# Softmax weights scaled in place by VectorE and turned by TensorE's transposing form, in place of a product with a diagonal matrix

## The chip, the cores and the metric

The kernel runs on one core of one Trainium2 chip. The core has TensorE (PE, with its weight loads shown as PEld), VectorE (DVE), ScalarE (ACT), GpSimd (POOL) and SyncE (SP, which issues the DMAs here). The metric is device time in microseconds of one execution, the median of three runs.

## The reference, cut to what matters

The program is a block of two mixer layers followed by a third block of another design; batch 1, 512 tokens, model width 1024. Nearly all of it is feed-forward and projection products. Two places compute a softmax attention:

- the latent attention of each of the two first layers: 4 heads, causal, scores of 96 dimensions (64 and 32 rotated), values of 64;
- the sparse attention of the last block: 8 heads of 64 dimensions, with a bias and a mask added to the scores.

Both are, for one head and one block of 128 queries:

```
s  = q @ k.T * scale + mask_or_bias        # 128 queries x keys
pr = softmax(s, axis=-1)
o  = pr @ v
```

## The kernel before, in words

`PairAttention` (L2592) is the common part, `LatentAttention` (L2712) and `SparseAttention` (L3525) are the two uses. A unit n is a pair of heads g and a query block t of 0 to 3; its scores are (t+1)*128 keys wide for each of the two heads, since later keys are masked. The latent attention has 8 units in each layer, the sparse one 16.

All engines run the same loop over steps n, each with its own part of several units, and only semaphores hold them together:

- TensorE in step n (`tensor`, L2650): the scores of unit n+1 (`score`, which waits for the exponentials of unit n-1), then it turns the weights of unit n-3 (`turn`, L2622), then it multiplies the turned weights of unit n-4 with the values (`weigh`, L2632).
- VectorE in step n (`vector`, L2660): the mask or bias is added to the scores of unit n, their maximum is taken over keys, and the shift -scale*max goes to ScalarE; then the reciprocals of the sums of unit n-1 are taken (two numbers per query).
- ScalarE in step n (`scalar`, L2684): the exponentials of unit n with their sums, then (sparse attention only) the two diagonal matrices of unit n-1, then the turned weights of unit n-3 are copied from PSUM.
- GpSimd: in the latent attention it makes the two diagonal matrices of unit n (`diagonals`, L2672); in the sparse attention it adds bias and mask for a later unit (L3544), held back by the shift of the unit two before, and some products of another branch (L3593, L3596).

A diagonal matrix is the 128x128 identity times the reciprocal of each row, 1/sum. `turn` multiplies a 128x128 block p of the exponentials with it, as p.T @ diag: that turns the block and divides by the sum in one product. The two heads have a PSUM bank each for the turned weights, so turning unit n waits until ScalarE has copied unit n-1.

The ring of weights p holds five units, and VectorE and ScalarE wait for the turning of the unit that used a place before.

In the latent stage (`latent_attention`, L2969) another piece of work is interleaved on all engines, one chunk c of eight in a step: GpSimd squares a chunk (L2902), TensorE sums it over dimensions (`norm`, L2954), ScalarE takes Ln and Exp (L2959, L2960), VectorE scales the chunk (`vector_norm`, L2965). VectorE has it last in its step, after the reciprocals; TensorE has it after `weigh`; ScalarE has it after the PSUM copies.

A stage ends with all engines meeting; then the next stage starts, so an attention's last unit ends on the path to the end of the program.

Of the kernel before, what the change touches and what calls it, by code (L numbers as in the profile page):

```python
# [24 lines left out]
ALU = mybir.AluOpType  # L25
ACT = mybir.ActivationFunctionType
AX_X = mybir.AxisListType.X

P = 128
S = 512  # L30
# [81 lines left out]
def repeat(ap, axis, n):  # L112

    wide = ap.unsqueeze(axis)
    shape = list(wide.shape)
    shape[axis] = n
    return wide.broadcast_to(shape)


def at_least(eng, sem, value):  # L120

    if not isinstance(value, int) or value > 0:
        eng.wait_ge(sem, value)
# [145 lines left out]
class Turner:  # L269
# [3 lines left out]
    names = ["turned", "turned_taken"]  # L273
# [60 lines left out]
class SplitHalves:  # L334


    names = ["x_rounded", "x_ready"]
# [2254 lines left out]
class PairAttention:  # L2592
# [2 lines left out]

    names = ["scored", "dve_step", "added_ready", "max_ready", "exp_ready", "sum_inverted", "diag_ready", "turned", "pt_ready",
             "o_done", "o_taken"]
    LAG, DIMS = 3, 64  # L2600
    pool_diagonals = False
    AFTER, RING = LAG + 1, LAG + 2

    def __init__(self, nc, ctx, name, pairs, scale, const, outputs):
        sb = lambda n, *s: ctx.enter_context(nc.sbuf_tensor(f"{name}_{n}", [P, *s], F32))
        bank = lambda n, *s: ctx.enter_context(nc.psum_tensor(f"{name}_{n}", [P, *s], F32))
        self.units = [(g, t) for g in range(pairs) for t in range(NT)]
        self.count, self.pairs, self.scale, self.ident = len(self.units), pairs, scale, const["ident"]
        self.steps = self.count + self.AFTER
        self.p, self.pt, self.diag = sb("p", self.RING, 2, S), sb("pt", 2, 2, S), sb("diag", self.RING, 2, P)  # L2610
        self.top, self.shift, self.total, self.inverse = (sb(n, self.RING, 2) for n in ("top", "shift", "total", "inverse"))
        self.ps = [bank(f"s{j}", 2, S) for j in range(2)]
        self.pr, self.po = [bank(f"t{j}", S) for j in range(2)], [bank(f"o{j}", S) for j in range(outputs)]

    def signals(self, *sems):
        (self.scored, self.dve_step, self.added_ready, self.max_ready, self.exp_ready, self.inverted, self.diag_ready,
         self.turned, self.pt_ready, self.o_done, self.o_taken) = sems

    def width(self, n):
# [1 line left out]

    def turn(self, pe, n):  # L2622
        slot = n % self.RING
        pe.wait_ge(self.diag_ready, 2 * (n + 1))
        for a in range(2):
            at_least(pe, self.pt_ready, 2 * (n - 1) + a + 1)
            for s in range(self.units[n][1] + 1):
                mm = pe.matmul(self.pr[a][:, s * P:(s + 1) * P], self.p[:, slot, a, s * P:(s + 1) * P], self.diag[:, slot, a, :],
                               start=True, stop=True)
            mm.then_inc(self.turned, 1)  # L2630

    def weigh(self, pe, n):  # L2632
# [27 lines left out]
    def vector(self, dve, n, own):  # L2660
# [6 lines left out]
        if 0 < n <= self.count:  # L2667
            slot = (n - 1) % self.RING
            dve.wait_ge(self.exp_ready, 2 * n)
            dve.reciprocal(self.inverse[:, slot, :], self.total[:, slot, :]).then_inc(self.inverted, 1)  # L2670

    def diagonals(self, pool, n):  # L2672
        slot = n % self.RING
        pool.wait_ge(self.inverted, n + 1)
        at_least(pool, self.turned, 2 * (n - self.RING + 1))
        for a in range(2):
            pool.tensor_scalar(self.diag[:, slot, a, :], self.ident, self.inverse[:, slot, a:a + 1], None, ALU.mult)\
                .then_inc(self.diag_ready, 1)

    def take_out(self, act, g):  # L2680
        act.wait_ge(self.o_done, NT * (g + 1))
# [2 lines left out]
    def scalar(self, act, n):  # L2684
        if n < self.count:
            w, slot = self.width(n), n % self.RING
            act.wait_ge(self.max_ready, n + 1)
            at_least(act, self.turned, 2 * (n - self.RING + 1))
            for a in range(2):
                act.activation(self.p[:, slot, a, 0:w], self.exponents(n, a), ACT.Exp, bias=self.shift[:, slot, a:a + 1],  # L2690
                               scale=self.scale, accum_out=self.total[:, slot, a:a + 1]).then_inc(self.exp_ready, 1)
        if 0 < n <= self.count and not self.pool_diagonals:
            slot = (n - 1) % self.RING
            act.wait_ge(self.inverted, n)
            for a in range(2):
                act.activation(self.diag[:, slot, a, :], self.ident, ACT.Copy, scale=self.inverse[:, slot, a:a + 1])\
                    .then_inc(self.diag_ready, 1)
        done = n - self.LAG - 2
        if done >= 0 and self.units[done][1] == NT - 1:
            self.take_out(act, self.units[done][0])  # L2700
        if 0 <= n - self.LAG < self.count:
            k = n - self.LAG
            for a in range(2):
                act.wait_ge(self.turned, 2 * k + a + 1)
                at_least(act, self.o_done, k - 1)
                act.activation(self.pt[:, k % 2, a, 0:self.width(k)], self.pr[a][:, 0:self.width(k)], ACT.Copy)\
                    .then_inc(self.pt_ready, 1)
        if n == self.steps - 1:
            self.take_out(act, self.pairs - 1)


class LatentAttention(PairAttention):  # L2712

    pool_diagonals = True

    def __init__(self, nc, ctx, name, m, const):
        PairAttention.__init__(self, nc, ctx, name, MH // 2, float(MQ) ** -0.5, const, 1)
# [251 lines left out]
def latent_attention(nc, name, m, const, dram):  # L2969


    with ExitStack() as ctx:
        att = LatentAttention(nc, ctx, name, m, const)
        spare = ctx.enter_context(nc.psum_tensor(f"{name}_norms", [P, S], F32))
        prep = LatentPreparation(m, const, att.p[:, :, :, :].rearrange("p n a s -> p (n a) s"), [bank[:, :] for bank in att.pr],
                                 *([ps[:, j, :] for j in range(2)] for ps in att.ps))
        gates = DeltaGates(nc, ctx, name, m, const, spare[:, :])
        chunks = 2 * GC
        with stage(nc, name, ["act_step", *prep.names, *gates.names, *att.names]) as (block, act_step, *sems):
            at = len(prep.names)  # L2980
            prep.signals(*sems[:at])
            gates.signals(*sems[at:at + len(gates.names)])
            att.signals(*sems[at + len(gates.names):])

            @block.sync
            def _(sp):
                prep.sync(sp, dram)

            @block.gpsimd
            def _(pool):  # L2990
                prep.squares(pool)
                prep.share(pool)
                pool.wait_ge(prep.shared, MH)
                for c in range(2):
                    gates.square(pool, c)
                for n in range(att.count):
                    if n + 2 < chunks:
                        gates.square(pool, n + 2)
                    att.diagonals(pool, n)

            @block.tensor
            def _(pe):
                prep.norms(pe)
                gates.sums(pe)
                prep.products(pe)
                gates.norm(pe, 0)
                prep.wait_all(pe)
                for n in range(att.steps):
                    att.tensor(pe, n)
                    if n + 1 < chunks:  # L3010
                        gates.norm(pe, n + 1)

            @block.scalar
            def _(act):
                own = Counted(act, act_step)
                act.preload_act_table_set(EXP_LN)
                gates.scalar_begin(act, own)
                prep.scalar_norms(act, own)
                gates.scalar_exps(act)
                prep.scalar_copies(act)  # L3020
                gates.scalar_norm(act, own, 0)
                for n in range(att.steps):
                    att.scalar(act, n)
                    if n + 1 < chunks:
                        gates.scalar_norm(act, own, n + 1)

            @block.vector
            def _(dve):
                own = Counted(dve, att.dve_step)
                gates.vector_begin(dve, own)  # L3030
                prep.clear(dve)
                gates.vector_gates(dve, own)
                prep.rotate_key(dve, own)
                prep.vector_norms(dve)
                gates.vector_end(dve)
                prep.rotate_queries(dve, own)
                prep.vector_keys(dve)
                for n in range(att.steps):
                    att.vector(dve, n, own)
                    if n < chunks:  # L3040
                        gates.vector_norm(dve, n)
# [903 lines left out]
```

## Time and profile before

| | us |
|---|---|
| median of 3 runs | 3485.35 (3482.27 to 3491.32) |
| the profiled execution | 3496.79 |
| its span, first to last instruction | 3494.9 |
| first latent attention, from its first scores | 584.3 to 620.8 |
| second latent attention, from its first scores | 1800.6 to 1835.5 |
| sparse attention | 3000.9 to 3059.8 |

The times of instructions in the rows below are microseconds from the start of the span. A group of instructions has a line of the kernel, an engine, an operation, the tile written and the tiles read; behind it stand busy time, the mean duration of one in ns, and what ended the idle time just before. A fp32 product of TensorE appears as two pairs of weight load and product in the trace, so a unit's turning of (t+1) blocks of two heads shows as 4(t+1) pairs. PEclk is the granted clock as a share of full speed, 1.00 is 2.4 GHz and 0.50 is 1.2 GHz.

### The profile page before, as it was taken

Reading aid. Unit: us, or ns where it says so; the run is one execution under the profiler, and the core shown is the slowest. Engines: PE = TensorE matmul, PEld = TensorE weight load, DVE = VectorE, ACT = ScalarE, POOL = GpSimd, SP = SyncE. Lnnn points to the kernel's source line nnn. Section 1 sums busy time; section 2 is a strip of 40 time slices with the busy share of each in tenths; the row PEclk is TensorE's granted clock in tenths of the full one; section 3 lists DMA queues with packets and bytes.
Section 4 is the critical chain, followed back from the end, with each engine's and each line's share of the span. In section 5 each row is a group of like instructions: output and inputs, shape, how many; then the busy total and the mean of one; then the engine's idle time right before and its main releaser. Section 6 shows DMA issues by size and latency. Waiting matters only on the chain. (4 is left out here: it accounts for less than half of the span.)

```text
span 3494.9 us, 59574 instructions
## 1 busy us (share of the span) xinstructions
PE 3304.6 (95%) x24514; PEld 2823.9 (81%) x24514; DVE 2335.3 (67%) x3196; ACT 1581.2 (45%) x2553; POOL 482.8 (14%) x399
## 2 busy tenths in 40 slices
PE   8999999899999999999998999999999989989998
PEld 8998775777998789986767789986899856669986
DVE  7877475448885488764845488755887258758852
ACT  5552435235552355524352365524655254645541
POOL 0003113540003000031135300030000100300001
PEclk9999999999999999999999999999999999999999
DMA  4235220012335223352200123342333222122331
GB/s 158 99 134 188 74 67 32 4 50 85 109 125 171 78 98 109 131 179 78 67 26 4 50 97 109 133 157 74 127 109 111 82 68 73 43 84 85 109 108 61
DMA packets 81589, 327.38 MB, mean 94 GB/s; under 512 B 11904, under 2 KB 11904, under 8 KB 65832
## 3 DMA queue, kind: packets, MB, share of 16 engines
q1 hardware_dynamic: 81320, 323.57, 27.4%
q8 instruction: 196, 3.21, 0.4%
q14 instruction: 73, 0.60, 0.1%
HBM read 321.15 MB, written 4.74 MB: 93 GB/s over the span
## 5 line engine op out<-in xcount | busy, mean ns | idle before, releaser
L236 DVE TENSOR_TENSOR w_low<-w_raw,w_high 128x1024 fp32r<-128x1024 f32 (+1 forms) x241 | 340.6, 1414 | 441.3 <-ACT w_high L228 440.4
L228 ACT ACTIVATE w_high<-w_raw 128x1024 fp32r<-128x1024 f32 (+1 forms) x241 | 284.7, 1183 | 526.1 <-PE ffa_ps L254 170.6
L834 DVE TENSOR_TENSOR w_low<-w_raw,w_high 128x1024 fp32r<-128x1024 f32 (+1 forms) x186 | 220.8, 1187 | 20.0 <-ACT w_high L713 10.6
L713 ACT ACTIVATE w_high<-w_raw 128x1024 fp32r<-128x1024 f32 (+1 forms) x186 | 190.3, 1023 | 3.1 <-PE ffa_ps L254 1.6
L252 PE MATMUL mix_proj_ps<-mix_x_high,w_high 128*128 128x512 f32 x416 | 169.7, 408 | 13.0 <-DVE mix_x_low L401 12.8
L254 PE MATMUL mix_proj_ps<-mix_x_high,w_low 128*128 128x512 f32 x416 | 166.1, 399 | 0.0
L253 PE MATMUL mix_proj_ps<-mix_x_low,w_high 128*128 128x512 f32 x416 | 166.0, 399 | 0.0
L252 PE MATMUL ffa_ps<-ffa_hid_high,w_high 128*128 128x512 f32 x352 | 140.9, 400 | 0.6 <-DVE w_low L236 0.6
L252 PE MATMUL b_f_ps<-b_f_hid_high,w_high 128*128 128x512 f32 x352 | 139.5, 396 | 0.6 <-DVE w_low L236 0.6
L254 PE MATMUL b_f_ps<-b_f_hid_high,w_low 128*128 128x512 f32 x352 | 139.2, 395 | 0.0
L253 PE MATMUL b_f_ps<-b_f_hid_low,w_high 128*128 128x512 f32 x352 | 139.2, 395 | 0.0
L254 PE MATMUL ffa_ps<-ffa_hid_high,w_low 128*128 128x512 f32 x352 | 139.0, 395 | 0.0
L253 PE MATMUL ffa_ps<-ffa_hid_low,w_high 128*128 128x512 f32 x352 | 138.9, 394 | 0.0
L596 PE MATMUL ffa_ps<-ffa_x_high,w_high 128*128 128x256 f32 x480 | 135.5, 282 | 0.1
L597 PE MATMUL ffa_ps<-ffa_x_low,w_high 128*128 128x256 f32 x480 | 135.6, 282 | 0.0
L598 PE MATMUL ffa_ps<-ffa_x_high,w_low 128*128 128x256 f32 x480 | 135.0, 281 | 0.0
L596 PE MATMUL b_f_ps<-b_f_x_high,w_high 128*128 128x256 f32 x480 | 134.9, 281 | 0.0
L597 PE MATMUL b_f_ps<-b_f_x_low,w_high 128*128 128x256 f32 x480 | 134.7, 281 | 0.0
L598 PE MATMUL b_f_ps<-b_f_x_high,w_low 128*128 128x256 f32 x480 | 134.7, 281 | 0.0
L252 PEld LDWEIGHTS mix_proj_ps<-mix_x_high,w_high 128*128 128x128 f32 x416 | 79.5, 191 | 41.9 <-issue 20.8
L254 PEld LDWEIGHTS mix_proj_ps<-mix_x_high,w_low 128*128 128x128 f32 x416 | 79.4, 191 | 18.9
L253 PEld LDWEIGHTS mix_proj_ps<-mix_x_low,w_high 128*128 128x128 f32 x416 | 79.7, 192 | 16.8
(748 smaller groups left out, 10954.8 us busy)
## 6 DMA issues: line engine op xcount, KB each, us to landing
ffa_quarters<-in_ffa_seven SPq DMA_DIRECT2D x40, 1024.0 KB, 4.9
ffb_quarters<-in_ffb_seven SPq DMA_DIRECT2D x40, 1024.0 KB, 4.8
b_f_quarters<-in_ffn_seven SPq DMA_DIRECT2D x40, 1024.0 KB, 5.0
w_raw<-in_mix_in SPq DMA_DIRECT2D x77, 512.0 KB, 3.5
w_raw<-in_ffa_out SPq DMA_DIRECT2D x32, 704.0 KB, 5.5
w_raw<-in_ffb_out SPq DMA_DIRECT2D x32, 704.0 KB, 5.3
w_raw<-in_ffn_out SPq DMA_DIRECT2D x32, 704.0 KB, 4.1
ffa_ada_raw<-in_w_ada SPq DMA_DIRECT2D x80, 256.0 KB, 3.0
```

What stands on the lines that cost most here:

```text
L228: act.activation(self.high[:, self.place(n, 0, kt)], self.raw[:, n % SLOTS, :kt * P], ACT.Copy).then_inc(self.rounded, 1)
L236: dve.tensor_tensor(self.low[:, whole], self.raw[:, n % SLOTS, :kt * P], self.high[:, whole].bitcast(F32), ALU.subtract).then_inc(self.spl ...
L252: pe.matmul(out, w_high, x_high[:, k0 + k, :], start=start and place == 0, stop=False)
L253: pe.matmul(out, w_high, x_low[:, k0 + k, :], start=False, stop=False)
L254: mm = pe.matmul(out, w_low, x_high[:, k0 + k, :], start=False, stop=stop and place == kt - 1)
L596: pe.matmul(out, high, x_high, start=start and k == 0, stop=False, skip_group_check=True)
L597: pe.matmul(out, high, x_low, start=False, stop=False, skip_group_check=True)
L598: mm = pe.matmul(out, low, x_high, start=False, stop=k == KH - 1, skip_group_check=True)
L713: act.activation(ops.split(group, r)[0], ops.source(group, r), ACT.Copy).then_inc(part_rounded, 1)
L834: dve.tensor_tensor(low, ops.source(group, r), high.bitcast(F32), ALU.subtract).then_inc(part_split, 1)
```

## The change

The diagonal matrices are gone, with their buffer, the instructions that made them on ScalarE and on GpSimd, and the semaphore `diag_ready`. VectorE, after the reciprocals of unit n-1, waits for its own reciprocals and multiplies the unit's exponentials by them in place: one instruction over both heads, 2*(t+1)*128 elements in each of 128 partitions, the second operand being the two reciprocals of each query repeated along the keys. It signals `scaled`. TensorE's `turn` waits for `scaled` and calls the transposing form with the identity in place of the product with the diagonal.

```diff
     def turn(self, pe, n):
         slot = n % self.RING
-        pe.wait_ge(self.diag_ready, 2 * (n + 1))
+        pe.wait_ge(self.scaled, n + 1)
         for a in range(2):
             at_least(pe, self.pt_ready, 2 * (n - 1) + a + 1)
             for s in range(self.units[n][1] + 1):
-                mm = pe.matmul(self.pr[a][:, s * P:(s + 1) * P], self.p[:, slot, a, s * P:(s + 1) * P], self.diag[:, slot, a, :],
-                               start=True, stop=True)
+                mm = pe.transpose(self.pr[a][:, s * P:(s + 1) * P], self.p[:, slot, a, s * P:(s + 1) * P], self.ident)
             mm.then_inc(self.turned, 1)
...
             dve.wait_ge(self.exp_ready, 2 * n)
             dve.reciprocal(self.inverse[:, slot, :], self.total[:, slot, :]).then_inc(self.inverted, 1)
+            dve.wait_ge(self.inverted, n)
+            weights = self.p[:, slot, :, 0:self.width(n - 1)]
+            dve.tensor_tensor(weights, weights, repeat(self.inverse[:, slot, :], 2, self.width(n - 1)), ALU.mult)\
+                .then_inc(self.scaled, 1)
-
-    def diagonals(self, pool, n):
-        slot = n % self.RING
-        pool.wait_ge(self.inverted, n + 1)
-        at_least(pool, self.turned, 2 * (n - self.RING + 1))
-        for a in range(2):
-            pool.tensor_scalar(self.diag[:, slot, a, :], self.ident, self.inverse[:, slot, a:a + 1], None, ALU.mult)\
-                .then_inc(self.diag_ready, 1)
...
-        if 0 < n <= self.count and not self.pool_diagonals:
-            slot = (n - 1) % self.RING
-            act.wait_ge(self.inverted, n)
-            for a in range(2):
-                act.activation(self.diag[:, slot, a, :], self.ident, ACT.Copy, scale=self.inverse[:, slot, a:a + 1])\
-                    .then_inc(self.diag_ready, 1)
...
                 for n in range(att.count):
                     if n + 2 < chunks:
                         gates.square(pool, n + 2)
-                    att.diagonals(pool, n)
```

## Rows read from the trace of the kernel before

**Rows 1.** The page's first part: busy time and share of the span of each engine.
```profile
PE 3304.6 (95%) x24514; PEld 2823.9 (81%) x24514; DVE 2335.3 (67%) x3196; ACT 1581.2 (45%) x2553; POOL 482.8 (14%) x399
```

**Rows 2.** Windows: length, busy PE, PEld, DVE, ACT, POOL, then PEclk, DMA.
```profile
3024.68:3035.67 10.99, 10.99 (x98) 8.06 (x96) 9.77 (x17) 10.21 (x33) 10.53 (x8) 1.00 0.01 2
3035.67:3046.66 10.99, 10.99 (x98) 8.07 (x96) 9.20 (x18) 10.04 (x33) 7.83 (x6) 1.00 0.01 2
...
584.30:609.60 25.30, 24.19 (x130) 15.02 (x130) 16.46 (x39) 19.07 (x52) 14.76 (x19) 1.00 0.00 1
609.60:621.00 11.40, 8.94 (x77) 7.64 (x76) 0.81 (x2) 5.61 (x14) 1.18 (x2) 0.85 0.01 1
```

**Rows 3.** Waits, 3024.68 to 3046.66, then 595 to 609.6: total, times, longest.
```profile
DVE b_att_p L3551 <- PE b_att_s L3535: 2.1, 5, 0.9
...
DVE gdn L2965 <- ACT mix_sq L2960: 7.1, 4, 2.8
```

**Rows 4.** Groups of instructions in the sparse attention, 3001 to 3060.
```profile
L2628 PE MATMUL b_att_t<-b_att_diag,b_att_p 128*128 128x128 f32 x160 | 24.0, 301 | 0.0
...
L3551 DVE TENSOR_TENSOR b_att_p<-b_att_s,b_att_added 128x256 f32<-128x256 f32 (+3 forms) x16 | 13.2, 823 | 10.1 <-PE b_att_s L3535 8.3 <-POOL b_att_added L3544 1.5
L2665 DVE TENSOR_REDUCE b_att_top<-b_att_p 128x2 f32<-128x256 f32 (+3 forms) x16 | 13.1, 820 | 0.6
...
L2696 ACT ACTIVATE b_att_diag<-squares,b_att_inverse 128x128 f32<-128x128 f32 x32 | 10.9, 387 | 0.0
...
L2666 DVE TENSOR_SCALAR b_att_shift<-b_att_top 128x2 f32<-128x2 f32 x16 | 7.2, 447 | 0.6
```

**Rows 5.** DVE groups by shape, 3020 to 3048; then a broadcast multiply (line view).
```profile
L2666 DVE TENSOR_SCALAR b_att_shift<-b_att_top 128x2 f32<-128x2 f32 x10 | 5.5, 553 | 0.3
L3551 DVE TENSOR_TENSOR b_att_p<-b_att_s,b_att_added 128x1024 f32<-128x1024 f32 x3 | 3.7, 1225 | 1.9 <-PE b_att_s L3535 1.8
...
L3551 DVE TENSOR_TENSOR b_att_p<-b_att_s,b_att_added 128x768 f32<-128x768 f32 x2 | 1.9, 958 | 0.1
...
L3551 DVE TENSOR_TENSOR b_att_p<-b_att_s,b_att_added 128x512 f32<-128x512 f32 x2 | 1.4, 691 | 1.1 <-PE b_att_s L3535 1.1
...
L3551 DVE TENSOR_TENSOR b_att_p<-b_att_s,b_att_added 128x256 f32<-128x256 f32 x2 | 0.8, 425 | 0.8 <-PE b_att_s L3535 0.8
...
L2418 DVE TENSOR_TENSOR mix_gc_kv<-mix_gc_free,decay x8: 681/692/692, 626.9 to 1864.8; 128x512 f32<-128x512 f32 x8
```

**Rows 6.** Timeline (start, length), PEld: eight transposing loads, then eight loads of `turn`.
```profile
627.00 0.91 PEld L2138 LDWEIGHTS mix_gc_py<-squares,gdn 128*128 128x128 f32 x8
...
3027.40 0.97 PEld L2628 LDWEIGHTS b_att_t<-b_att_diag,b_att_p 128*128 128x128 f32 x8 [0.33 <-issue]
```

**Rows 7.** Timeline of the sparse attention: a shift beside a GpSimd product.
```profile
3026.00 1.26 POOL L3593 TENSOR_TENSOR b_heads_out<-b_heads_out,b_gate 128x512 f32<-128x512 f32 x1
...
3026.13 1.16 DVE L2666 TENSOR_SCALAR b_att_shift<-b_att_top 128x2 f32<-128x2 f32 x1
```

**Rows 8.** Timeline of the first latent attention's early units.
```profile
588.19 1.38 POOL L2677 TENSOR_SCALAR mix_ma_diag<-squares,mix_ma_inverse 128x128 f32<-128x128 f32 x2 [4.11 <-DVE mix_ma_inverse L2670]
...
588.28 0.82 DVE L2965 SCALAR_TENSOR_TENSOR gdn<-gdn,mix_sq 128x512 f32<-128x512 f32 x1 [0.18 <-ACT mix_sq L2960]
...
590.90 0.81 DVE L2965 SCALAR_TENSOR_TENSOR gdn<-gdn,mix_sq 128x512 f32<-128x512 f32 x1 [0.20 <-ACT mix_sq L2960]
...
593.53 0.69 DVE L2965 SCALAR_TENSOR_TENSOR gdn<-gdn,mix_sq 128x512 f32<-128x512 f32 x1
...
595.05 1.13 PE L2722 MATMUL mix_ma_s<-mix_km,mix_qm 128*128 128x256 f32 x4 [0.32 <-ACT mix_ma_p L2690]
```

**Rows 9.** Windows of PE (length, busy, PEclk, DMA), and a timeline row of 1845.
```profile
1846.00:1850.00 4.00, 4.00 (x90) 0.68 0.02 6
...
3014.00:3018.00 4.00, 4.00 (x18) 0.50 0.01 2
3018.00:3022.00 4.00, 4.00 (x27) 0.83 0.00 0
...
1845.54 1.97 PE L2149 MATMUL mix_gc_free<-squares,mix_gc_wide 128*128 128x128 f32 x8 [2.66 <-POOL mix_gc_wide L2371]
```

More of the change, by code:

```diff
@@ L2592 @@
 class PairAttention:
-    names = ["scored", "dve_step", "added_ready", "max_ready", "exp_ready", "sum_inverted", "diag_ready", "turned", "pt_ready",
+    names = ["scored", "dve_step", "added_ready", "max_ready", "exp_ready", "sum_inverted", "scaled", "turned", "pt_ready",
              "o_done", "o_taken"]
     LAG, DIMS = 3, 64
-    pool_diagonals = False
     AFTER, RING = LAG + 1, LAG + 2
@@ L2609, in __init__ @@
         self.steps = self.count + self.AFTER
-        self.p, self.pt, self.diag = sb("p", self.RING, 2, S), sb("pt", 2, 2, S), sb("diag", self.RING, 2, P)
+        self.p, self.pt = sb("p", self.RING, 2, S), sb("pt", 2, 2, S)
         self.top, self.shift, self.total, self.inverse = (sb(n, self.RING, 2) for n in ("top", "shift", "total", "inverse"))
@@ L2615, in signals @@
     def signals(self, *sems):
-        (self.scored, self.dve_step, self.added_ready, self.max_ready, self.exp_ready, self.inverted, self.diag_ready,
+        (self.scored, self.dve_step, self.added_ready, self.max_ready, self.exp_ready, self.inverted, self.scaled,
          self.turned, self.pt_ready, self.o_done, self.o_taken) = sems
@@ L2712 @@
 class LatentAttention(PairAttention):
-    pool_diagonals = True
     def __init__(self, nc, ctx, name, m, const):
```

## The prediction

> **What bounds the kernel now.** I read the page's first part, then the timeline of the three attention stages, then windows and waits inside them. TensorE is busy 95% of the span [rows 1], but the change lives in about 36, 35 and 59 us of it, 130 us or 4%: nothing outside is touched. So the question is which engine sets the pace in those stages.
>
> In the sparse attention the four units of a pair of heads repeat every 10.99 us once the stage is up to speed. In two such stretches TensorE is busy all 10.99 us, ScalarE 10.0 to 10.2, VectorE 9.2 to 9.8, GpSimd 7.8 to 10.5 [rows 2]. So TensorE paces and the others are close behind; what little room VectorE has, 2.1 us in both stretches, it spends waiting for scores [rows 3]. Before 3020 the stage runs at another pace: the clock is at 0.50 [rows 9], and of VectorE's 8.3 us of waiting for scores [rows 4] all but the 2.1 us lies before 3022.5.
>
> In the latent attention VectorE waits in the first steps only 0.18 and 0.20 us for ScalarE's chunk and then not at all [rows 8], while from 595 on its four waits of that kind come to 7.1 us [rows 3]. So the first units are paced by VectorE and ScalarE together, the later ones by TensorE, which is busy 24.19 of 25.30 us [rows 2]. The last 11.40 us are a chain of turning, copying and weighing, with VectorE busy for 0.81 us [rows 2].
>
> **What goes.** ScalarE loses 32 diagonals of 387 ns, 10.9 us, in the sparse stage [rows 4]. GpSimd loses 16 of some 0.6 to 0.7 us per latent layer (one pair is the 1.38 us of [rows 8]). Neither paces a steady stretch, so I take nothing for them on the path; ScalarE would then hold 10.1 - 10.9/4 = 7.4 of 10.99 us. The gain is bounded by about 1 us in each stage, where a PSUM copy of an early unit stands behind two diagonals (2 x 0.387 us) and TensorE's next turning behind that copy.
>
> **What TensorE's other form costs.** The trace has transposes of the same shape elsewhere: eight loads in 0.91 us against eight of `turn` in 0.97 [rows 6]. A lone load is 0.14 and 0.19 us there, so the spacing is (0.91-0.14)/7 = 0.110 and (0.97-0.19)/7 = 0.111 us: the same pace, in the same number of pairs. With 160 pairs in the sparse stage [rows 4] and 80 in each latent one that is 320 x 0.001 = 0.3 us. If the shorter first load shows on each of the 32 units it is another 32 x 0.05 = 1.6 us. I take 0, bounds -2 and 0. The Trainium skill, "Perfetto Trace Analysis", section Transposes, asks for the transposing form since it skips arithmetic; these rows show no time in that.
>
> **What VectorE gains in work.** One multiply per unit over 256, 512, 768 or 1024 elements. The nearest rows are the bias additions of the same shapes, 425, 691, 958 and 1225 ns; a multiply by a repeated operand of 512 elements took 692 ns, so repetition costs nothing [rows 5]. That is 3.30 us for four units (13.2/4 by [rows 4]): 13.2 us in the sparse stage, 6.6 in each latent one. Behind the multiply on VectorE stand the next unit's addition and maximum, for which ScalarE's exponentials wait, and for these TensorE's scores two units later. The wait for its own reciprocal is a few hundredths of a us.
>
> *Sparse stage.* In the two steady stretches VectorE would hold 9.77 + 3.30 = 13.1 and 9.20 + 3.30 = 12.5 us of 10.99: at face value 2.1 + 1.5 = 3.6 us too much. But part of its busy time is standing still. The shift is 128x2 elements, 0.17 us undisturbed, yet 16 of them took 7.2 us [rows 4], so 7.2 - 2.7 = 4.5 us are stalls; the one at 3026.13 ends at 3027.29, just as the GpSimd product beside it ends at 3027.26 [rows 7]. The stall lasts to a fixed end. If a multiply pushes the shift later, the stall shrinks by as much. From 3020 on ten shifts took 5.5 us [rows 5], of which 5.5 - 10 x 0.17 = 3.8 us are stalls; without them the surplus becomes 3.6 - 3.8, about nothing. Against this, a VectorE operation with two SBUF inputs beside GpSimd took 0.82 in place of 0.69 us [rows 8], 1.19 times; on two groups that is 2 x 0.6 = 1.2 us, and some shifts will meet other GpSimd work. I take +1.5 us, bounds -1 and +5. In the units before 3020 the multiplies fit under the waits for scores: 0. At the end of the stage the last multiply is done long before its block is turned, since other products and three units stand ahead of it on TensorE.
>
> The Trainium skill, "GPSIMD Engine Reference", section "1. Specifications", says that GpSimd's SBUF interfaces are shared with VectorE instructions in a two-port mode or with two SBUF inputs. By that the new multiply, unlike the addition from PSUM, would contend; the 0.82 us row agrees that it is slowed, and disagrees with a wait until GpSimd is done.
>
> *Latent stages.* The multiplies of units 0, 1, 2 (0.42, 0.69, 0.96 us) come in steps with 0.18, 0.20 and 0 us of room [rows 8]. The first delays the next unit by 0.42 - 0.18 = 0.24, less 0.13 since GpSimd's diagonals no longer slow the chunk beside them; the second by 0.69 - 0.20 - 0.12 = 0.37. So the exponentials of unit 3 are late by 0.11 + 0.37, about 0.5, with the own waits 0.6 us; TensorE's scores at 595.05 wait for exactly these [rows 8], and from there TensorE is busy without a gap, so that 0.6 us stays. The third multiply falls on unit 4, whose exponentials ScalarE reaches over 1 us after its shift. Later multiplies fit into the 7.1 us. Bounds: 0, and 0.42 + 0.69 + 0.96 - 0.38 = 1.7 us. The second layer's stage starts with the same steps at the same distances. For both: +1.2, bounds 0 and 3.4.
>
> **Sum.** 0 (TensorE) + 1.5 (sparse) + 1.2 (latent) = +2.7 us. Against the profiled execution: 3496.79 to 3499.5. That execution lies 11.4 us above the median, outside the stages in question as far as the rows tell, so I put the same +2.7 on the median: 3488 us.
>
> **Rivals.**
>
> *Transposing lets the clock fall (slower).* `turn` is 5.5 of TensorE's 11 busy us in a steady group. If the transposing form doesn't count as work for whatever grants the clock, the sparse stage starts at 0.50 as now [rows 9] and stays there. The stretch from 3024.68 to 3059.8 is 35 us at full speed; at half it takes at most 35 more, and since copies and other waits don't double, some 10 to 30; I price it at +18, with the +2.7 above: 3506. For it: the stage already sits at 0.50 through a stretch in which TensorE was busy 4.00 of 4.00 us [rows 9]. Against: at 1845.54 eight transposing pairs take 1.97 us at half speed and the clock is back within the window that follows, 0.68 on average [rows 9], though they were half of TensorE's work until then. It decides if PEclk is below 1.00 after 3025. The Trainium skill, "TensorE: Matmul & The Clock Gate", section "Part 4: PE-mode transpose", says that transposes do not count as busy in the same way; the row at 1845.54 speaks against it without settling it. Chance 0.12.
>
> *VectorE becomes the bound.* The stalls stay as they are and GpSimd, busy 10.53 of 10.99 us in one group [rows 2], is slowed too: +5 in the sparse stage, +3.4 in the latent ones, 3494. For it: at most 1.2 and 1.8 us of room per group. Against: the stalls' fixed ends. Chance 0.23.
>
> *The relief counts.* ScalarE free of 10.9 us, GpSimd of its diagonals, loads shorter by 1.6: -1 per stage, less -1.6, so about -4.5 with the multiplies covered: 3481. Against: TensorE paces. Chance 0.15.
>
> **How the numbers follow.** The forecast, 3488, has 0.50. 0.3% is 10.5 us, about what a measurement tells from no change: 3474.9 to 3495.8 is "same". The forecast, the relief and most of VectorE's case lie inside; the runs of before alone spread over 9 us. Slower: the clock's 0.12 and a tail of VectorE's case, 0.15. Faster by over 10.5 us has no term in the sum, 0.05 for what the rows don't show. Same 0.80. Range: 3479 (relief and spread) to 3506 (VectorE's case and the lower half of the clock's).
>
> **What would show it.** In the changed trace: no line of diagonals; multiplies of 0.42 to 1.23 us, up to a fifth longer beside GpSimd; TensorE's turning at 0.11 us per pair; a steady group of 11 to 12 us with PEclk 1.00; shifts that stall less than 4.5 us in all; the latent stages longer by about half a us before 596. It is wrong if PEclk falls in the sparse stage, if a group takes over 12.5 us, or if any stage becomes shorter by more than 2 us.

## The result, and the profile after

The changed kernel takes 3497.8 us (median of 15 runs, 3491.8 to 3504.0), the kernel before 3488.7 us (15 runs beside them): a ratio of 1.0025, interval 1.0018 to 1.0032, about 9 us more. The forecast was +2.7 us, put on a median of three runs (3485.35), 3488 in all; the time is 10 us above that and inside the range, and 3.4 of the 10 are the difference between the medians of three and of fifteen runs. But the 9 us are the rest of two larger movements of opposite sign, and the prediction sized neither of them.

The two profiled executions don't show the 9 us: 3497.0 us after stands against 3494.9 before, because stretches that no kernel here changes vary by several us from one execution to the next (the one between the two latent stages took 1173.0 to 1180.1 us in the ten traces). So everything below is compared stage by stage. A stage is counted from its first scores to the first product of what follows it. In the changed kernel these four starts (timeline, TensorE; start, length) are:

```profile
583.87 0.90 PE L2708 MATMUL mix_ma_s<-mix_km,mix_qm 128*128 128x128 f32 x5 [1.39 <-DVE mix_km L2856]
616.14 0.29 PE L2117 MATMUL mix_gc_px<-gdn 64*64 64x128 f32 x1 [0.95 <-PEq L145]
...
2988.41 0.93 PE L3520 MATMUL b_att_s<-b_k,b_q 64*128 64x128 f32 x8 [1.71 <-PEq L145]
...
3061.86 1.55 PE L1162 MATMUL b_mo_ps<-b_mo_msq,squares 128*128 128x512 f32 x3 [1.63 <-ACT b_mo_msq L1173]
```

616.14 - 583.87 = 32.27 and 3061.86 - 2988.41 = 73.45. In the same way, from one profiled execution of each kernel of this study (us; the last column is what is left of the span behind the sparse stage):

| kernel | first latent | second latent | sparse | after it |
|---|---|---|---|---|
| before | 36.70 | 35.15 | 59.86 | 434.2 |
| changed | 32.27 | 33.64 | 73.45 | 435.1 |
| latent changed only | 32.27 | 33.64 | 59.86 | 434.5 |
| sparse changed only | 36.74 | 35.16 | 73.46 | 435.2 |
| sparse: ScalarE multiplies | 32.26 | 33.63 | 57.07 | 436.2 |
| sparse: little GpSimd | 32.26 | 33.80 | 57.32 | 436.0 |
| product in place of transposing form | 35.53 | 35.54 | 73.51 | 434.2 |
| multiply reads PSUM | 32.27 | 33.78 | 74.77 | 435.7 |
| multiply in scalar form | 31.42 | 32.84 | 75.92 | 437.8 |
| best version | 31.43 | 31.42 | 57.14 | 436.1 |

The change makes the latent stages 4.4 and 1.5 us shorter and the sparse one 13.6 us longer, and about 1 us is lost behind it: +8.6. Where two kernels have the same code in a stage, their times of it agree within 0.2 us, unless TensorE's clock has a half-speed stretch there in one of them.

Line numbers are now those of the changed kernel (and, with each experiment, of its own kernel): `turn` is L2627, the multiply L2671, the shift L2664, the bias addition L3536. Busy time of the whole span, against [rows 1]: TensorE 13.5 us less, VectorE 39.6 more.

```profile
PE 3291.1 (94%) x24354; PEld 2805.4 (80%) x24354; DVE 2374.9 (68%) x3228; ACT 1570.7 (45%) x2521; POOL 465.9 (13%) x367
```

The windows that answer to [rows 2] (length, then busy PE, PEld, DVE, ACT, POOL, PEclk): two steady groups of four units, the whole first latent stage, and 3.4 us of the second.

```profile
3013.65:3029.55 15.90, 11.85 (x76) 7.26 (x76) 15.49 (x20) 7.87 (x25) 12.80 (x8) 0.79 0.00 0
3029.55:3045.45 15.90, 11.62 (x76) 6.95 (x76) 15.49 (x21) 7.86 (x25) 12.79 (x8) 0.79 0.00 1
...
583.87:616.14 32.27, 27.45 (x166) 15.96 (x167) 24.60 (x48) 23.97 (x64) 5.30 (x5) 1.00 0.00 1
...
1820.70:1824.10 3.40, 3.40 (x21) 2.49 (x20) 0.00 (x0) 1.54 (x4) 0.00 (x0) 0.50 0.02 5
```

A group, the four units of a pair of heads, takes 15.90 us in place of 10.99; VectorE is busy for 15.49 of them, TensorE for under 12. The waits of the two groups (3013.65 to 3045.45) have turned round against [rows 3]: ScalarE waits for VectorE, and TensorE for ScalarE.

```profile
ACT b_att_p L2684 <- DVE b_att_shift L2664: 16.1, 8, 2.9
PEld b_att_s L3520 <- ACT b_att_p L2684: 10.5, 8, 2.3
PE b_att_s L3520 <- ACT b_att_p L2684: 8.2, 7, 2.0
```

The groups of instructions of the sparse stage, against [rows 4]:

```profile
L2671 DVE TENSOR_TENSOR b_att_p<-b_att_p,b_att_inverse 128x256 f32<-128x256 f32 (+3 forms) x16 | 30.3, 1891 | 0.6
L3529 POOL TENSOR_TENSOR b_att_added<-b_bias,b_drop 128x256 f32<-128x256 f32 (+3 forms) x12 | 20.4, 1702 | 16.1 <-DVE b_att_shift L2664 15.9
...
L2627 PE MATMUL b_att_t<-squares,b_att_p 128*128 128x128 f32 x80 | 15.3, 326 | 2.9 <-ACT b_att_pt L2694 2.6
...
L3536 DVE TENSOR_TENSOR b_att_p<-b_att_s,b_att_added 128x256 f32<-128x256 f32 (+3 forms) x16 | 13.0, 813 | 1.6 <-POOL b_att_added L3529 1.5
L2664 DVE TENSOR_SCALAR b_att_shift<-b_att_top 128x2 f32<-128x2 f32 x16 | 3.6, 228 | 0.5
```

Two things stand out. The turning has 80 pairs, where the product with the diagonal had 160 [rows 4]. And sixteen multiplies take 30.3 us, where sixteen bias additions of the same shapes take 13.0. Of the timeline, VectorE first, GpSimd below:

```profile
3009.14 2.62 DVE L2671 TENSOR_TENSOR b_att_p<-b_att_p,b_att_inverse 128x256 f32<-128x256 f32 x1
...
3017.86 2.06 DVE L2671 TENSOR_TENSOR b_att_p<-b_att_p,b_att_inverse 128x768 f32<-128x768 f32 x1
...
3049.10 0.96 DVE L2671 TENSOR_TENSOR b_att_p<-b_att_p,b_att_inverse 128x768 f32<-128x768 f32 x1
...
3009.12 2.35 POOL L3529 TENSOR_TENSOR b_att_added<-b_bias,b_drop 128x1024 f32<-128x1024 f32 x1 [2.69 <-DVE b_att_shift L2664]
...
3017.84 1.27 POOL L3529 TENSOR_TENSOR b_att_added<-b_bias,b_drop 128x512 f32<-128x512 f32 x1 [0.42 <-DVE b_att_shift L2664]
3019.07 1.98 POOL L3578 TENSOR_TENSOR b_heads_out<-b_heads_out,b_gate 128x512 f32<-128x512 f32 x1
```

The shift releases GpSimd's next sum and, through the reciprocals, VectorE's multiply. GpSimd starts 0.02 us earlier, and the multiply of 256 elements (0.42 us by itself) ends at 3011.76, 0.29 after that sum. The one of 768 ends at 3019.92, 0.81 after; and now GpSimd's next product, 1.26 us in [rows 7], takes 1.98. Whoever comes second waits for the other's end. In this way 13 of the 16 multiplies run beside a GpSimd instruction. For the last three GpSimd has nothing left to do, and they take what was priced: the one of 768 elements at 3049.10 takes 0.96 us.

### The profile page after: what moved, and what is told of

Its sections match the earlier page's. It is cut to its first block and busy times, and to the rows that moved or that the text cites. A ratio compares the mean times of both kernels' runs of the same rounds, so it can differ in the third digit from the quotient of the medians.

```text
span 3497.0 us, 59214 instructions
## 1 busy us (share of the span) xinstructions
PE 3291.1 (94%) x24354; PEld 2805.4 (80%) x24354; DVE 2374.9 (68%) x3228; ACT 1570.7 (45%) x2521; POOL 465.9 (13%) x367
```

## The experiments

**One half at a time.** The first kernel has the change in the latent attentions alone, the second in the sparse one alone, by a switch in each class (cut from the edits against the kernel before).

```diff
     pool_diagonals = True
+    how, form = "dve", "T"
...
 class SparseAttention(PairAttention):
+
+    how, form = "diag", "T"
```

> Only the two latent attentions are changed; the sparse one stays as before. Theory T (the transposing form takes one pair of load and product per block where the fp32 product takes two, so each latent layer gets about 4.5 us shorter, and the loss is all in the sparse stage): 9 to 10 us under before, 0.997 of it, sparse stage 59.9 us as before. Rival C (the gain in the latent layers is something else, or is lost when the clock falls since transposes do not count as work): less than 5 us under before, PEclk below 1.00 between 595 and 610.

> Only the sparse attention is changed; the latent ones stay as before. Theory T: the multiply beside GpSimd's two-input additions stalls as in the changed kernel, group of four units 15.9 us, sparse stage 73 us, 13 to 19 us over before (1.004 to 1.0055). The two halves then sum to the measured net of the whole change. Rival (the two stages' changes are not independent): the loss is under 10 us.

Latent only: 3486.0 us (11 runs) against 3488.9 (28), ratio 0.9988 (0.9979 to 0.9997), by the ratio some 4 us less. Sparse only: 3499.3 (6 runs), ratio 1.0031 (1.0019 to 1.0042), some 11 us more. In the table each half gives exactly the stages that it gives in the whole change, so the halves are independent and of opposite sign. The latent gain was expected too high, since I took the first layer's 4.4 us for both; the sparse stage is as expected, its total some 2 us under the expected range, into which the upper end of the interval reaches. Of the signs of rival C the total came, under 5 us less, but not the clock: it stays at 1.00 throughout the first latent stage. That the two halves affect each other, the rival of the other kernel, is excluded by the stages.

**The latent gain.** Why 4.4 us in one layer and 1.5 in the other? The stage of before that [rows 2] shows ended with a clock of 0.85 on average; 3.4 us of it stood at half speed, while the second one ran at full speed throughout (windows, kernel before):

```profile
612.90:616.30 3.40, 3.40 (x21) 2.85 (x19) 0.00 (x0) 0.98 (x2) 0.00 (x0) 0.50 0.00 0
...
1800.64:1835.79 35.15, 31.58 (x206) 21.36 (x207) 17.27 (x40) 24.64 (x64) 15.95 (x21) 1.00 0.00 1
```

So 36.70 - 35.15 = 1.55 us is the price of the half-speed stretch. After the change the first layer has none and the second has one (1820.70 to 1824.10 above), for 33.64 - 32.27 = 1.37 us. Full speed against full speed it is 35.15 to 32.27, 2.9 us per layer. One more kernel keeps everything of the change but the form of the turning (cut from the edit against the kernel before; `block` is the same 128x128 block of p):

```diff
+                elif self.form == "T":
+                    mm = pe.transpose(self.pr[a][:, s * P:(s + 1) * P], block, self.ident)
+                else:
+                    mm = pe.matmul(self.pr[a][:, s * P:(s + 1) * P], block, self.ident, start=True, stop=True)
...
+    how, form = "dve", "M"
```

> The changed kernel with one thing put back: the scaled weights are turned by an ordinary product with the identity instead of the transposing form, in both attentions. Theory T (the fp32 product takes two pairs of load and product per block, the transposing form one, and that is the latent layers' gain): 160 pairs in the sparse turn line and 80 in each latent one again, latent stages 35 to 37 us as in the kernel before instead of 32.3 and 33.6, sparse stage 73 to 76 us since VectorE paces it there, total 13 to 17 us over before, 4 to 8 over the changed kernel. Rival R (the latent gain comes from GpSimd's and ScalarE's relief): latent stages stay at 32.3 and 33.6, total as the changed kernel.

3502.5 us (5 runs) against 3487.4 (9), ratio 1.0043 (1.0029 to 1.0057). Its first latent stage and two steady groups of its sparse stage (windows), then its instructions for the latent turning, the sparse multiply and the sparse turning:

```profile
583.10:618.63 35.53, 31.59 (x206) 21.36 (x207) 23.86 (x48) 24.80 (x64) 5.46 (x5) 1.00 0.00 1
...
3016.61:3032.52 15.91, 12.97 (x102) 8.88 (x100) 15.50 (x21) 7.87 (x25) 12.81 (x8) 0.89 0.00 1
3032.52:3048.43 15.91, 11.51 (x101) 8.14 (x99) 15.49 (x21) 7.86 (x25) 12.80 (x8) 1.00 0.01 1
```

```profile
L2640 PE MATMUL mix_ma_t<-squares,mix_ma_p 128*128 128x128 f32 x80 | 10.5, 278 | 1.6 <-ACT mix_ma_pt L2728 1.6
...
L2685 DVE TENSOR_TENSOR b_att_p<-b_att_p,b_att_inverse 128x256 f32<-128x256 f32 (+3 forms) x16 | 30.3, 1893 | 0.6
L2640 PE MATMUL b_att_t<-squares,b_att_p 128*128 128x128 f32 x160 | 24.5, 302 | 1.8 <-ACT b_att_pt L2728 1.6
```

The pairs are back, 206 matmuls in the stage in place of 166, and with them 31.59 - 27.45 = 4.1 us of TensorE, 0.10 us each, of which 35.53 - 32.27 = 3.3 are on the path. They are won behind the last shift, which comes no earlier with the transposing form (22.80 us after the start, against 22.54), where the rest of turning and weighing takes 9.47 us in place of 12.99. GpSimd's relief is the same here (5.5 us busy), and the stage is as long as before and a little more. So the latent gain is the transposing form's half number of pairs. And 35.53 - 35.15 = 0.4 us is what the multiplies cost in a latent layer, less what GpSimd's relief may give back. In the sparse stage the 80 pairs more cost nothing, 73.51 against 73.45: TensorE doesn't pace it any longer.

**The sparse loss.** The rivals were the standstill beside GpSimd, a multiply that is slow by itself, and TensorE's clock, which falls to 0.79 in the groups above. The first kernel leaves VectorE's instructions as they are in number and shape and cuts GpSimd's sum to one column per head (it leaves out the mask and all but the first two heads' bias); in the second ScalarE multiplies.

```diff
-            pool.tensor_tensor(self.added[:, n % 2, :, 0:w], bias[:, :, S - w:S],
-                               repeat(self.m.drop[:, t, 0:w], 1, 2), ALU.add).then_inc(self.added_ready, 1)
+            pool.tensor_tensor(self.added[:, n % 2, :, 0:1], bias[:, :, S - w:S - w + 1],
+                               repeat(self.m.drop[:, t, 0:1], 1, 2), ALU.add).then_inc(self.added_ready, 1)
...
-        own(dve.tensor_tensor(p[:, :, 0:w], self.ps[n % 2][:, :, 0:w], self.added[:, n % 2, :, 0:w], ALU.add))
+        own(dve.tensor_tensor(p[:, :, 0:w], self.ps[n % 2][:, :, 0:w], self.m.bias_first[:, :, S - w:S], ALU.add))
```

> The changed kernel, but GpSimd's sum of bias and mask in the sparse attention is cut to one column per head, and VectorE adds the first two heads' bias in its place for all heads: the mask and the other heads' bias are left out. VectorE's instructions are the same in number and shape. Theory T (the multiply stands still until a concurrent two-input GpSimd product ends): multiplies of 0.42, 0.69, 0.96 and 1.22 us except beside the other branch's products, some 15 us in all instead of 30.3; a group of four units 11 to 13 us in place of 15.9; sparse stage 60 to 65 us; total 3 to 10 us under before. Rival P (the multiply itself is slow, from its repeated operand or from reading and writing the same tile): 30 us, 15.9 us a group, total 9 us over before.

```profile
L2685 DVE TENSOR_TENSOR b_att_p<-b_att_p,b_att_inverse 128x256 f32<-128x256 f32 (+3 forms) x16 | 15.1, 944 | 0.6
...
3029.47 0.45 DVE L2685 TENSOR_TENSOR b_att_p<-b_att_p,b_att_inverse 128x256 f32<-128x256 f32 x1
...
3029.45 0.19 POOL L3570 TENSOR_TENSOR b_att_added<-b_bias,b_drop 128x2 f32<-128x2 f32 x1 [1.56 <-DVE b_att_shift L2677]
```

The same sixteen instructions take 15.1 us; with a GpSimd sum of 0.19 us beside it a multiply takes 0.45. (GpSimd's products of the other branch are still there; one of 1024 elements beside such a product takes 2.07 us.) The stage falls to 57.32 us (less than I expected), a group to 11.9, the time to 3484.4 (11 runs; ratio 0.9985, 0.9977 to 0.9994). So neither its form nor its writing in place makes the multiply slow.

```diff
+            for a in range(2):
+                weights = self.p[:, slot, a, 0:self.width(n - 1)]
+                act.activation(weights, weights, ACT.Copy, scale=self.inverse[:, slot, a:a + 1]).then_inc(self.scaled, 1)
```

> The latent attentions as changed; in the sparse attention the transposing form, but ScalarE multiplies the weights in place (one Copy with a scale per head) and VectorE does what it did before. Theory T (VectorE's operation with two SBUF operands waiting for GpSimd is the whole loss): sparse stage 59 to 63 us, a group of four units 11.0 to 12.0 us with ScalarE the busiest at 11 to 12, total 6 to 10 us under before. Rival C (the loss is TensorE's clock, which falls since transposes do not count): PEclk as low as in the changed kernel and sparse stage about 73 us still, total above before. Between the two: PEclk low in places while the stage is near 60 us, in which case the clock falls but costs little.

Windows of this kernel (ScalarE multiplies): a steady group, and all of the stage from 18 us after its start.

```profile
3013.35:3024.50 11.15, 8.95 (x80) 5.50 (x78) 9.74 (x17) 11.14 (x34) 10.68 (x9) 1.00 0.00 0
...
3005.40:3044.10 38.70, 31.29 (x266) 19.49 (x263) 25.20 (x44) 34.84 (x97) 21.35 (x16) 1.00 0.00 1
```

57.07 us in the stage (59 to 63 were expected); 3483.4 in all (11 runs; ratio 0.9984, 0.9975 to 0.9993), 5 to 6 us less where 6 to 10 were expected. TensorE transposes as much as in the changed kernel, and PEclk is 1.00: the form alone doesn't bring the clock down. Nor does the clock make the loss: with the product the multiplies stand still as well, and a group takes 15.91 us with PEclk at 0.89 and 1.00, where the transposing form takes 15.90 at 0.79. In the changed kernel the clock falls while TensorE is idle for 4 us of each group; why it falls less with the product, whose groups have a similar idle time, is not separated here. The group is hardly shorter than before (11.15 against 10.99), though TensorE has 2 us less to do in it: ScalarE, busy for 11.14 of the 11.15 us, took over the bound. Of the 2.8 us won in the stage, 0.9 are there by the seventh shift (18.5 us after the start, 19.3 before) and 1.7 behind the last one, where turning and weighing end on the path (12.6 us, 14.3 before). And 2.0 are lost again behind the stage (436.2 against 434.2). There a half-speed stretch, some 130 us after the stage's start, lasts 6.8 us in place of 3.4 (windows, this kernel and the kernel before):

```profile
3114.65:3121.40 6.75, 4.72 (x11) 3.27 (x12) 5.22 (x9) 6.62 (x10) 0.00 (x0) 0.50 0.93 376
...
3131.97:3135.37 3.40, 3.38 (x8) 2.20 (x9) 3.07 (x6) 3.34 (x6) 0.00 (x0) 0.50 1.00 424
```

The column "after it" of the table goes with this stretch: 434.2 to 434.5 us in the three kernels where it lasts 3.4 us, 435.1 and more in the seven where it lasts 6.8. No run changes the clock alone, so that it is the cause is argued and not shown.

**What makes the multiply stand still.** Two more kernels, one run each, are read for their durations and not for the time. In one, ScalarE leaves the exponentials in PSUM, and the multiply reads them there:

```diff
+                out = self.ps[n % 2][:, a, 0:w] if self.through_psum else self.p[:, slot, a, 0:w]
...
+            source = self.ps[(n - 1) % 2][:, :, 0:self.width(n - 1)] if self.through_psum else weights
+            dve.tensor_tensor(weights, source, repeat(self.inverse[:, slot, :], 2, self.width(n - 1)), ALU.mult)\
```

> The changed kernel, but in the sparse attention ScalarE writes the exponentials into the scores' PSUM bank and VectorE's multiply reads them there, so only its second operand (the reciprocals) and its result are in SBUF. TensorE's next scores into that bank then wait for the multiply, so the time is no measure here; the multiplies' durations are. Theory T2 (the standstill needs two SBUF operands): 16 multiplies in 13 to 15 us, 0.42, 0.69, 0.96, 1.22, like the bias additions beside the same GpSimd work. Rival S (any VectorE instruction stands still beside a two-input GpSimd sum, whatever it reads): still 25 us or more. Stage 70 to 85 us by the added wait in both.

```profile
L2676 DVE TENSOR_TENSOR b_att_p<-b_att_s,b_att_inverse 128x256 f32<-128x256 f32 (+3 forms) x16 | 13.2, 825 | 0.6
...
3025.47 0.42 DVE L2676 TENSOR_TENSOR b_att_p<-b_att_s,b_att_inverse 128x256 f32<-128x256 f32 x1
...
3025.45 2.35 POOL L3537 TENSOR_TENSOR b_att_added<-b_bias,b_drop 128x1024 f32<-128x1024 f32 x1 [1.10 <-DVE b_att_shift L2668]
```

Beside the same GpSimd sum of 2.35 us, with the same 0.02 us between the starts, the multiply of 256 takes 0.42 us in place of 2.62. The sixteen take 13.2 us. (The stage still takes 74.77 us, 3499.5 in all; now TensorE's scores wait for the multiply to free the bank, 12.0 us from 3013 to 3050.) In the other, VectorE's scalar form, which has one tensor operand, does it:

```diff
-            dve.tensor_tensor(weights, weights, repeat(self.inverse[:, slot, :], 2, self.width(n - 1)), ALU.mult)\
-                .then_inc(self.scaled, 1)
+            for a in range(2):
+                weights = self.p[:, slot, a, 0:self.width(n - 1)]
+                dve.tensor_scalar(weights, weights, self.inverse[:, slot, a:a + 1], None, ALU.mult).then_inc(self.scaled, 1)
```

> The changed kernel, but VectorE multiplies with its scalar form, one instruction per head, with the reciprocal as a scalar per partition: one SBUF tensor operand in place of two, in both attentions. Theory T2 as stated (two SBUF operands are needed for the standstill): 32 multiplies in the sparse stage in 13 to 16 us, a group of four units 11 to 13 us. Theory T3 (the shift of rows 7, scalar form with one SBUF operand, stood still as well, so what counts is that the instruction goes from SBUF to SBUF in this form): the multiplies stand still beside GpSimd too, 22 us or more, group 14 us or more.

```profile
L2672 DVE TENSOR_SCALAR b_att_p<-b_att_p,b_att_inverse 128x128 f32<-128x128 f32 (+3 forms) x32 | 32.8, 1066 | 0.6
...
3027.86 2.61 DVE L2672 TENSOR_SCALAR b_att_p<-b_att_p,b_att_inverse 128x128 f32<-128x128 f32 x2
...
3027.84 2.35 POOL L3529 TENSOR_TENSOR b_att_added<-b_bias,b_drop 128x1024 f32<-128x1024 f32 x1 [2.29 <-DVE b_att_shift L2664]
...
593.66 0.75 DVE L2672 TENSOR_SCALAR mix_ma_p<-mix_ma_p,mix_ma_inverse 128x384 f32<-128x384 f32 x2
```

The last row is of the latent stage; in the changed kernel the same unit has

```profile
593.51 0.96 DVE L2671 TENSOR_TENSOR mix_ma_p<-mix_ma_p,mix_ma_inverse 128x768 f32<-128x768 f32 x1
```

In the sparse stage the scalar form stands still all the same, 32.8 us, so "two SBUF operands" was too narrow: the scalar form from SBUF to SBUF waits too, as the shift of [rows 7] did. The Trainium skill, "SBUF — State Buffer", section "Who interferes with whom", has both as one rule: GpSimd shares a port pair with VectorE, as an exclusive lock for a whole instruction, and VectorE takes it with two SBUF inputs or in a two-port mode, which a tensor-scalar operation can enter. The traces agree beside GpSimd's sums and products of two inputs: 2.62 and 2.61 us, 0.42 from PSUM, and 1.98 in place of 1.26 us for GpSimd when it comes second. They don't beside GpSimd's scalar form [rows 8], where an operation with two SBUF inputs was held up by 0.13 us only; more on that below. In the latent stage, where little of GpSimd's work is left, the scalar form is the faster one: 2 x 384 elements in 0.75 us, against 0.96 for 768. The stage is 0.85 us shorter with it (31.42 against 32.27). How much of that comes from the multiplies themselves is open, since with the other form two scalings of chunks also stand still beside GpSimd (1.55 and 1.53 us in place of 0.69), and here none does.

**The version that these point to:** ScalarE's multiply in the sparse attention, VectorE's scalar form in the latent ones.

> The version that the runs point to: in the sparse attention ScalarE multiplies the weights in place (as in the run with ScalarE, 57.1 us there), in the latent ones VectorE multiplies with its scalar form (31.4 and 32.8 us in the run with that form, 32.3 and 33.6 with the repeated operand). Theory: the stages add up without touching each other, latent 31.4 and 32.8, sparse 57.1, 59.9 - 57.1 + 5.3 + 2.3 = 10.4 us less than before in the three stages, total 8 to 11 us under before and 17 to 20 under the changed kernel. Rival (the latent gain of the scalar form is taken back in the state chunks behind it, by the clock's half-speed stretches moving): no better than the run with ScalarE, 5 to 6 us under before.

3479.4 us (11 runs) against 3489.4 (15), ratio 0.9974 (0.9965 to 0.9983), about 9 us under the kernel before. That is also some 18 us under the changed kernel (3497.8). Against ScalarE's multiply alone (ratio 0.9984) the intervals overlap; there the gain shows in the latent stages only, 0.8 and 2.2 us. The stages add up as expected, and more, since neither latent stage has a half-speed stretch; 2 us are given back behind the sparse one.

## Why the prediction was right and wrong

*What TensorE's other form costs: failed.* The form takes one pair per block, not two. "The same pace, in the same number of pairs" rested on [rows 6], two rows of "x8" with one spacing. The spacing was right: the changed kernel's `turn` has, for eight,

```profile
3027.19 0.86 PEld L2627 LDWEIGHTS b_att_t<-squares,b_att_p 128*128 128x128 f32 x8 [0.76 <-issue]
```

(0.86 - 0.14)/7 = 0.10 us. But those eight turn eight blocks, and the eight of `turn` before turned four; the number of pairs of the transposing line was not set against its number of blocks. The term was 0 with bounds -2 and 0; it is -3.3 us per latent layer, and in the sparse stage 8 to 9 us of TensorE that nobody waits for. The rule of the Trainium skill that I weighed against it, to turn with the transposing form ("Perfetto Trace Analysis", Transposes), was right here, by these 3.3 us.

*What VectorE gains in work, sparse stage: failed.* The term was +1.5, bounds -1 and +5; it is +13.6. The price per multiply was right (13.2 us for sixteen, and 13.2 where they read PSUM). Wrong was "disagrees with a wait until GpSimd is done": I let one row, a 0.82 us operation beside GpSimd's scalar form [rows 8], outvote the shift that I had myself seen stand still until GpSimd's end [rows 7]. Four multiplies of a steady group take 2.06 + 2.07 + 2.61 + 1.25 = 8.0 us where 3.3 were priced. Of the 4.9 us by which the group grew, 4.0 go when GpSimd's sums are cut (15.90 to 11.9); the 0.9 left are VectorE's added work, priced, and what it still stands beside the other branch's products. The start is no accident either: one shift releases both engines, so they meet in 13 of 16 units.

The term for the units before 3020 was wrong too, "0", with the multiplies under the waits for scores. The seventh shift ends those units (timeline, the kernel before and the changed one):

```profile
3020.28 0.17 DVE L2666 TENSOR_SCALAR b_att_shift<-b_att_top 128x2 f32<-128x2 f32 x1
...
3013.65 0.17 DVE L2664 TENSOR_SCALAR b_att_shift<-b_att_top 128x2 f32<-128x2 f32 x1
```

It comes 25.2 us after the stage's start in place of 19.3, so 5.9 of the 13.6 us are lost there; the steady part adds 9.0, and the part behind the last shift gives back 1.3. That the shift's stalls shrink was right (its sixteen took 7.2 us before and take 3.6).

Why the operation of 0.82 us was not held up for longer is open. What its partner was matters: in the changed kernel the same operation meets a GpSimd product of two inputs and takes 1.55 us, until 0.55 us after the product's end (first pair below); before, beside GpSimd's scalar form again but begun 0.35 us after it, it took 0.69 (second pair).

```profile
594.39 1.55 DVE L2951 SCALAR_TENSOR_TENSOR gdn<-gdn,mix_sq 128x512 f32<-128x512 f32 x1
...
594.35 1.04 POOL L2888 TENSOR_TENSOR norm<-gdn 128x512 f32<-128x512 f32 x1 [1.59 <-PE mix_ma_norms L2940]
...
596.61 0.69 DVE L2965 SCALAR_TENSOR_TENSOR gdn<-gdn,mix_sq 128x512 f32<-128x512 f32 x1 [1.31 <-ACT mix_sq L2960]
...
596.26 1.51 POOL L2677 TENSOR_SCALAR mix_ma_diag<-squares,mix_ma_inverse 128x128 f32<-128x128 f32 x2
```

So the row of [rows 8] gave the price of another pair of instructions than the new one.

*Latent multiplies: right, and by the mechanism named.* +0.6 us per layer against 0.4 measured with the product: TensorE's scores that stood at 595.05 [rows 8], 10.70 us after the start, come after 11.08, and the stage ends 0.4 us later.

*What goes: right as far as it shows.* With the product, which has the same relief, no latent stage is shorter than the one of before that ran at full speed. A small gain under the price of the multiplies isn't excluded.

*The rivals.* "VectorE becomes the bound" came true in the sparse stage (VectorE busy for 15.49 of 15.90 us), but at 13.6 us and not 5, and not for its reason: the shift's stalls didn't stay, the multiplies brought their own. And it stands against a latent gain that no case had. "Transposing lets the clock fall" has its sign, PEclk below 1.00 after 3025, but not its price: the two runs named above, ScalarE's multiply and the product, show that the loss is not the clock's. "The relief counts" shows no gain.

*The sum.* All three signs named for a wrong prediction appeared: PEclk below 1.00, a group over 12.5 us, a stage shorter by more than 2. The time lies in the range by luck: -5.9 in the latent stages and +13.6 in the sparse one nearly cancel.

## What to carry to other kernels

Before moving an elementwise step to VectorE, list what GpSimd runs at that moment and who releases it: beside a GpSimd sum or product of two inputs, an instruction from SBUF to SBUF with two tensor inputs, or in the scalar form, cost nearly its own time plus the rest of GpSimd's instruction here (2.62 us in place of 0.42), while one that reads PSUM cost its own time alone (0.42). When the rows of a trace are merged, count pairs against blocks before calling two forms equal. And time a change of several places stage by stage: here one half was worth keeping and the other not.

## What the runs showed of the hardware beyond that

A half-speed stretch of 3.4 us costs 1.4 to 1.6 us in a latent stage, and which layer has it, or neither, changes with the kernel; a difference of that size between like stages isn't by itself an effect of the edit. In this kernel's scalar form, two instructions over 384 elements are faster than one two-operand instruction over 768 (0.75 against 0.96 us), as long as GpSimd is quiet.
